# Swapping the two PSUM bank groups of a head's output, moving its gate product behind a chunk of values, and moving one weight split in S5

## What was changed

Three things change. In a head, the first half of the output columns goes to bank group `A` and the second to `B` (before: `B`, then `A`), with the waits that follow from this, and VectorE's adds read them so. At the start of a head the first of the four chunks of v goes ahead of the gate product, and the other three follow it. In S5, ScalarE evicts the second half of `a_in` behind three chunk splits, and the fourth split comes behind the eviction (before: behind all four).

```diff
@@ ScalarE, S5
             for u in range(2):
-                split()
+                split(3 if u else 4)
                 act.wait_ge(weights_used, used_after(f"a_in.{u}"))
                 if u == 0:
                     act.wait_ge(tmp_free, 20)
                 for j in range(T4):
                     act.activation(AS[:, u, :, j, :], bank(f"a_in.{u}", j).rearrange("p (g q) -> p g q", q=S5_GROUP),
                                    ACT.Copy).then_inc(banks_act, 1)
+            split(1)
             for u in range(2):
                 evac(f"s5_t.{u}", [UT[:, 16 * u + 4 * m:16 * u + 4 * m + 4, :].rearrange("p r c -> p (r c)")
                                    for m in range(4)], ACT.Copy)
@@ VectorE, head
                     for t in range(TT):
-                        dve.tensor_tensor(YO2[:, t, u * NC:(u + 1) * NC], (B, A)[u][t], YO2[:, t, u * NC:(u + 1) * NC],
+                        dve.tensor_tensor(YO2[:, t, u * NC:(u + 1) * NC], (A, B)[u][t], YO2[:, t, u * NC:(u + 1) * NC],
                                           ALU.add).then_inc(y2_add, 1)
@@ TensorE, head
                 n = head_base(h)
 
+                unit(n + V_AT, A, H, nowait, True, tile, chunks=(0,), bank_ready=lambda m: pe.wait_ge(y2_add, h * 8 + (m + 1)))
                 pe.wait_ge(gu_in, h * 32 + 32)
-                pe.wait_ge(y2_add, h * 8 + 4)
+                pe.wait_ge(y2_add, h * 8 + 6)
                 pe.wait_ge(qk_copied, h * 4 + 2)
                 for m in range(2):
                     mm = pe.matmul(B[m], GU[0:LOWRANK + 1, m * P:(m + 1) * P], LR[0:LOWRANK + 1, :], start=True, stop=True)
                 mm.then_inc(g_out, 1)
+                unit(n + V_AT, A, H, nowait, True, tile, chunks=(1, 2, 3))
                 pe.wait_ge(qk_copied, h * 4 + 4)
-                unit(n + V_AT, A, H, nowait, True, tile, bank_ready=lambda m: pe.wait_ge(y2_add, h * 8 + (4 + m + 1)))
+                pe.wait_ge(y2_add, h * 8 + 8)
                 pe.wait_ge(g_read, h * 2 + 2)
                 unit(n + R_AT, B, H, nowait, False)
...
-                unit(n + out_at(last), B, O, o_ready, True, tile, slot0=0, per=2, bank_ready=free_b)
-                pe.wait_ge(o_f, h * 4 + 4)
-                unit(n + (out_at(last) + 2), A, O, nowait, True, tile, slot0=2, per=2)
+                unit(n + out_at(last), A, O, o_ready, True, tile, slot0=0, per=2,
+                     bank_ready=lambda m: pe.wait_ge(o_f, h * 4 + (m + 1)))
+                unit(n + (out_at(last) + 2), B, O, nowait, True, tile, slot0=2, per=2, bank_ready=free_b)
```

## The program it belongs to

```python
def gla_branch(p, w_gate_up, b_gate, norm_g):
    q, k, v, r, lr = jnp.split(
        p, [GLA_DK, 2 * GLA_DK, 2 * GLA_DK + GLA_DV, 2 * GLA_DK + 2 * GLA_DV], axis=-1)
    g = jax.nn.log_sigmoid((lr @ w_gate_up + b_gate).astype(f32)) / GLA_TAU
    ...
    o = gla_chunked(heads(q, GLA_HK) * (GLA_HK ** -0.5), heads(k, GLA_HK),
                    heads(v, GLA_HV), heads(g, GLA_HK))
    o = rms_norm(o, norm_g)
    return o.reshape(bsz, seq, GLA_DV).astype(p.dtype) * jax.nn.silu(r)
# second_block, odd layer:
            p = u @ od_w_in[j]
            y = gla_branch(p, gla_w_gate_up[j], gla_b_gate[j], gla_norm_g[j]) @ od_w_out[j]
# second_block, even layer:
            p = u @ ev_w_in[j]
            a_in, a_z, b_val, b_gate, b_z = jnp.split(...)
            ya = s5_layer(a_in, ...)
```

## The kernel as it stood

| | |
|---|---|
| median of 3 runs | 1710.68 us (1704.87 to 1711.6) |
| profiled execution: time, span | 1705.67 us, 1703.9 us |
| TensorE (PE) busy | 1650.7 us, 97% |
| VectorE (DVE) busy | 938.4 us, 55% |
| ScalarE (ACT) busy | 661.1 us, 39% |
| GpSimd (POOL) busy | 203.2 us, 12% |
| chain of waits: share of PE | 92% |
| mean granted clock of TensorE | 0.991 |

### One profiled run, no edit

How to read it: one execution, slowest core, us unless ns; L and a number is a source line. 1 busy time by engine, 2 the same in 40 slices (tenths; PEclk the granted TensorE clock), 3 DMA queues, 4 the chain that set the end, 5 groups by cost and what they waited for, 6 DMA issues and landing times.

```text
span 1703.9 us, 19616 instructions
## 1 busy us (share of the span) xinstructions
PE 1650.7 (97%) x7630; PEld 1350.5 (79%) x7630; DVE 938.4 (55%) x1310; ACT 661.1 (39%) x931; POOL 203.2 (12%) x234
## 2 busy tenths in 40 slices
PE   6999999999999999999999999999989999999997
PEld 5888888878888888887998888877768687887775
DVE  4266264643245333566999999863634453454446
ACT  5333332233211213344454544674334343243442
POOL 4990000000000000004223220211000000000000
PEclk9999999999999999999999999999999999999999
DMA  8464533233233333217869885886224123231211
GB/s 253 125 177 124 143 96 121 79 131 112 99 99 93 94 97 99 99 63 258 187 149 211 195 171 160 181 206 159 65 56 128 40 75 98 62 100 60 74 50 62
DMA packets 151289, 206.72 MB, mean 121 GB/s; under 512 B 52027, under 2 KB 75051, under 8 KB 150187
## 3 DMA queue, kind: packets, MB, share of 16 engines
q1 hardware_dynamic: 131979, 173.62, 32.8%
q0 software_dynamic: 17568, 29.89, 10.8%
q10 hardware_dynamic: 1664, 2.13, 0.4%
HBM read 190.94 MB, written 14.68 MB: 121 GB/s over the span
## 4 chain that ended last, share of the span: by engine, by line
PE 92%; ACT 3%; DVE 2%; DMA 1%; issue 1%; SPq 0%; ACTq 0%; DVEq 0%
PE PS L2130 80%; PE PS L2108 1%; PE PS L2354 1%; PE PS L2406 1%; PE PS L2424 1%; PE PS L2288 1%; PE PS L2239 1%; PE PS L2415 1%; PE PS L2255 1%; DMA T<-d_tm 1%; ACT XN L921 1%; DMA WL<-in_conv_w_pw_dram 1%; PE PS L2434 1%; ACT WH L914 0%; PE PS L2395 0%
## 5 line engine op out<-in xcount | busy, mean ns | idle before, releaser
L2130 PE MATMUL PS<-HH,WH 128*128 128x512 f32 x1216 | 477.8, 393 | 6.0 <-DVE HL L1391 3.2
L2130 PE MATMUL PS<-HH,WL 128*128 128x512 f32 x1216 | 474.8, 390 | 0.0
L2130 PE MATMUL PS<-HL,WH 128*128 128x512 f32 x1216 | 474.7, 390 | 0.0
L914 ACT ACTIVATE WH<-WR 128x1024 fp32r<-128x1024 f32 x200 | 211.5, 1061 | 627.5 <-PE PS L2130 583.3
L1367 DVE TENSOR_TENSOR WL<-WR,WH 128x1024 fp32r<-128x1024 f32 x144 | 185.2, 1295 | 411.9 <-ACT WH L914 411.6
L2130 PEld LDWEIGHTS PS<-HH,WH 128*128 128x128 f32 x1216 | 229.3, 189 | 55.9 <-issue 6.4
L2130 PEld LDWEIGHTS PS<-HL,WH 128*128 128x128 f32 x1216 | 229.4, 189 | 47.9 <-issue 1.0
L2130 PEld LDWEIGHTS PS<-HH,WL 128*128 128x128 f32 x1216 | 229.1, 188 | 47.9
L2130 PE MATMUL PS<-WH,HH 128*128 128x512 f32 x384 | 153.1, 399 | 6.2 <-DVE WL L1367 4.0
L1774 DVE SCALAR_TENSOR_TENSOR TMP<-CP,PRM,TMP 128x512 f32<-128x512 f32 x232 | 155.2, 741 | 0.0
L2130 PE MATMUL PS<-WH,HL 128*128 128x512 f32 x384 | 151.4, 394 | 0.0
(11 more groups left out here) (343 smaller groups left out, 1963.1 us busy)
## 6 DMA issues: line engine op xcount, KB each, us to landing
WR<-in_w_in_dram SPq DMA_DIRECT2D x96, 512.0 KB, 3.8
WR<-in_od_w_in_dram SPq DMA_DIRECT2D x32, 512.0 KB, 4.0
WR<-in_ev_w_in_dram SPq DMA_DIRECT2D x24, 512.0 KB, 4.7
WL<-in_ev_w_in_dram POOLq DMA_DIRECT2D x24, 512.0 KB, 7.7
WR<-in_ev_w_in_dram SPq DMA_DIRECT2D x32, 256.0 KB, 3.2
WR<-in_ev_w_out_dram SPq DMA_DIRECT2D x16, 512.0 KB, 4.0
WR<-in_od_w_in_dram SPq DMA_DIRECT2D x32, 256.0 KB, 3.5
WR<-in_od_w_out_dram SPq DMA_DIRECT2D x16, 512.0 KB, 3.7
```

What stands on the lines that cost most here:

```text
L914: act.activation(WH[:, n % RING, :, :], WR[:, n % RING, :, :], ACT.Copy).then_inc(w_hi, 1)
L2130: mm = pe.matmul(out_banks[m], st, mv, start=(kt == 0 and i == 0), stop=(kt == 2 * per - 1 and i == 2))
```

## Timing with the edit

New time over old: 1.0110, so slower.

| | before | after |
|---|---|---|
| median, us | 1708.49 (4 runs, 1704.87 to 1711.6) | 1726.99 (4 runs, 1723.77 to 1728.19) |
| ratio to before, 95% interval | | 1.0110 (1.0094 to 1.0126) |
| span of the profiled execution, us | 1703.9 | 1726.5 |
| mean granted clock of TensorE | 0.991 | 0.986 |

The change makes the kernel slower by 1.1%, 18.5 us by the medians. The time was forecast at 1721.5 us, within 1711.5 to 1726; the direction was right, and the time lies just above the range. With the fourth run the median before is 2.2 us lower than the one that the forecast started from, so a forecast change of 11.0 us stands against a measured one of 18.5 us, 7.5 us more.

The account below looks back on a forecast made before the run. TensorE, running 97% of the span, was taken as the bound, so only its idle gaps counted: 9.9 + 2.0 + 2.1 - 2.1 - 0.9 = +11.0 us, giving 1721.5 us, range 1711.5 to 1726.

Parts of the forecast that it names:

- The wait before r: Before r in each of three heads: TensorE waits about 3.3 us for the chain of 19.7 us, 9.9 us in all.
- The first head: First head: gate product no longer hidden in the wait for v weights, 2.0 us, plus about 2.1 us before r.
- The swap of the bank groups: Heads: output columns no longer start in banks that q/k copies free; a wait of 2.1 us over three heads goes.
- S5: S5 input: second eviction starts 2 us earlier, taking most of a 2.40 us wait; next evictions stay; 0.9 us gained.
- the sum: Whole kernel: 9.9 + 2.0 + 2.1 - 2.1 - 0.9 = +11.0 us, with no later slack in a head giving it back.
- the slower v of the first head: First head: v runs a little slower there, given with the about 2.1 us wait before r.
- The rival that the forecast named: Heads: chain runs shorter when started later, r never waits; about 1709.5 us; chance of within 0.5% was 0.29.

## Looking back

### Why the prediction was right in direction and too low in time

The main cause is the place of the gate product. It starts a chain of 19.7 us on ScalarE and VectorE (Abs, Exp, Ln, scan, decays, decayed q and k) at whose end, by program order, the first r weights are split. Moved behind one of the four chunks of v, it leaves only 16.4 us of v (three chunks of 5.46 us) to hide that chain, and TensorE, which sets the end, waits before r in each of the four heads. Three runs show it. With the product back in front and all else kept, the kernel took 1709.56 us (1.0016 of before, against 1.0110 for the change). With the product left late but the first r split taken out from behind the chain, it took 1704.22 us (0.9985). With nothing but the S5 part applied to the kernel before it took 1706.05 us (0.9989), so that part costs nothing.

Step by step:

- **The wait before r: right.** Forecast were 3.3 us in each of three heads; the trace shows 3.28, 3.28 and 3.17 us. The method was to take the chain's length from the trace of before (gate product's end to the first low half of r, 19.7 us), subtract what v still covers (three chunks of 5.46 us), and see that neither depends on the change. After it the chain is again 19.7 us.
- **The first head: 1.2 us too low.** Forecast were 2.0 us for the product, which had been hidden in a wait for weights, and 2.1 us before r. The wait ahead of v came out as forecast: 1.2 and 1.3 us with the product between them became one of 4.51 us, of which 2.0 us are new. Before r it was 3.27 us, not 2.1, since the slow part of v lay ahead of the gate product and the three chunks behind it ran at full clock.
- **The swap of the bank groups: right as far as the trace goes.** Forecast was that the waits for the copies of q and k, 2.1 us over three heads, go away, and they are gone from the trace. Their worth in time was not measured alone.
- **S5: right in kind, for part of the reason.** With the second half of `a_in` evicted ahead of the fourth split, a wait of 2.40 us shrinks; forecast was a gain of only 0.9 us, because the next eviction stays where it was. The first product of the states started 1.1 us earlier, behind a new wait of 1.94 us for just that eviction. Part of the gain was clock, which the forecast didn't price: behind the old wait the second transposes took 2.96 us, now 1.94. In the measured time the part can't be told from nothing.
- **What the sum left out: the clock. This step failed.** The sum took the change to be worth what it does to TensorE's idle gaps, and priced a wait at its own length. But TensorE came out of three of the four waits before r, and out of the one before the first v, at a granted clock of 0.50 (1.2 GHz), and the matmuls after it took 0.63 us where they take 0.39, for 3 to 6 us. In the 7 us behind the waits of the heads the trace shows 12.0 us of full-clock time missing, before 3.4 us. The forecast for the heads was 11.9 us (9.9 + 2.0 + 2.1 - 2.1), the traces show 12.9 us of waits and 8.6 us of clock, of which 1.2 us stand behind a wait that both kernels have. The run that filled the same waits with unread matmuls shows the second as a cost of its own: the clock stayed at 1.00 in the filled places and the kernel took 1715.28 us, 1.0049 of before, 0.61% less than the changed kernel, although the waits' length stayed in it as filling.

The forecast could have seen it. In the trace of before, the stretch behind the two short waits of the first head already has a mean clock of 0.95 (1275 to 1310 us), and the one behind the 4.1 us wait of the last head 0.90. The prediction even used the slower v of the first head as a number and didn't ask where it came from.

The Trainium skill, in TensorE: Matmul & The Clock Gate, Part 1, says of the gate that "the default state is throttled, and activity releases the throttle". The traces agree: the clock is at 0.50 behind four of the five waits for weights (17.5 us in all) and at 1.00 where the same waits were filled. By that rule a wait of TensorE can have a second price behind it, which here was two thirds of the first (8.6 us to 12.9).

The rival that the forecast named, that the chain would run shorter when it starts later, didn't come about: it took 19.7 us both times. The value splits weren't in its way before either: in the second head VectorE was through with them at 1389.8 us and idle for 2.69 us ahead of its first step of the chain at 1392.48.

### What to carry to other kernels

Before a product is moved back on the engine that bounds, look for the chain that it starts on the other engines, and for what stands behind that chain in their program order; here it was not the decays that were needed in time but an unrelated weight split queued behind them, and moving that split alone turned a loss of 1.1% into a small gain. Price a new wait of TensorE of about 3 us at up to twice its length (here 12.9 us of waits brought 8.6 us of lost clock, and single waits of 3.2 to 3.3 us between nothing and 2.8 us), by what the trace shows after its present waits. A short wait that hides other work (the gate product in the first head) is no free gap: take the work out and the wait stays whole.

### What the runs showed of the hardware

- The same wait doesn't always cost the clock. Of four waits of 3.17 to 3.28 us ahead of r, three were followed by a stretch at half clock and one (at 1420.85) by full clock throughout:

```profile
1307.00:1310.00 3.00, 2.94 (x7) 2.36 (x8) 3.00 (x4) 2.98 (x6) 0.00 (x0) 0.50 0.62 178
1420.80:1424.00 3.20, 3.15 (x14) 2.60 (x15) 3.20 (x3) 3.18 (x6) 0.00 (x0) 1.00 0.57 165
1533.00:1539.50 6.50, 6.28 (x16) 4.99 (x17) 3.57 (x4) 3.82 (x7) 0.00 (x0) 0.55 0.72 218
```

  The middle row issues 14 matmuls in 3.2 us; the first, 7 in 3.0 us. In the S5 input of the kernel before, a wait of 2.40 us was followed by half clock; in the changed kernel one of 1.94 us was not.
- It can fall behind a shorter wait too. With the gate product in front, a wait of 1.46 us and the product (1.97 us) were followed by a fall of the clock in the third head and not in the second, for the same wait and the same product:

```profile
1500.00:1502.00 2.00, 2.00 (x6) 1.62 (x7) 1.33 (x2) 1.98 (x3) 0.00 (x0) 0.62 0.24 30
...
1388.00:1392.00 4.00, 4.00 (x15) 2.36 (x13) 3.01 (x4) 2.29 (x3) 0.00 (x0) 1.00 0.15 22
```

  In the kernel before, the same product without a wait ahead of it was followed by full clock in three heads of three. How much of the fall is the wait's and how much the product's is not shown.

- Matmuls whose result nobody reads keep the clock up through a wait: with 14 of them in each of the four waits of some 3.2 us it stayed at 1.00. Where the work is there to be had, real work in the gap is of course better, and here removing the wait was worth 0.64% more than filling it (0.9985 against 1.0049).
